# Four heads at once in the second and third attention, and a new order of all steps

**Profile.** One profiled execution on the slowest core, in us unless ns is written; L12 is line 12 of the kernel. 1 busy time (PEld: TensorE's weight loads), 2 busy tenths in 40 slices (PEclk: granted clock), 3 DMA queues, 4 the chain that ended last, 5 costly groups with the idle time before them and its releaser, 6 DMA issues.

```text
span 814.4 us, 14821 instructions
## 1 busy us (share of the span) xinstructions
PE 801.8 (98%) x5854; PEld 747.8 (92%) x5854; DVE 602.5 (74%) x1140; ACT 550.7 (68%) x1045; POOL 0.2 (0%) x4
## 2 busy tenths in 40 slices
PE   8999999999999999999999999999999999999997
PEld 8989899999999899988989999998899888888886
DVE  7999997989987995876657475866757667564664
ACT  7876876699977888767455465668866756553652
POOL 0000000000000000000000000000000000000000
PEclk9999999999999999999999999999999999999999
DMA  9533344665564544464837365444434657554451
GB/s 329 191 103 130 105 147 144 201 201 169 182 202 130 175 137 130 155 226 137 281 117 248 130 238 178 130 133 153 149 111 157 211 177 236 188 175 167 166 181 52
DMA packets 40676, 137.83 MB, mean 169 GB/s; under 512 B 4640, under 2 KB 6176, under 8 KB 40608
## 3 DMA queue, kind: packets, MB, share of 16 engines
q1 hardware_dynamic: 39600, 135.70, 50.0%
q10 hardware_dynamic: 1008, 1.20, 0.4%
HBM read 135.83 MB, written 1.05 MB: 168 GB/s over the span
## 4 chain that ended last, share of the span: by engine, by line
PE 88%; DVE 9%; ACT 1%; issue 1%; DMA 1%; ACTq 0%; DVEq 0%
PE bank L796 15%; PE bank L803 15%; PE bank L798 14%; PE bank L797 14%; PE bank L804 7%; PE bank L807 5%; PE bank L809 5%; PE bank L808 5%; DVE weights_lo L1753 2%; PE bank L1171 2%; DVE temp L1753 1%; DMA weights_raw<-stream_dram 1%; DVE arena L1753 1%; DVE operand L1753 1%; DVE temp L1756 1%
## 5 line engine op out<-in xcount | busy, mean ns | idle before, releaser
L1753 DVE TENSOR_TENSOR weights_lo<-weights_raw,weights_hi 128x1024 fp32r<-128x1024 f32 (+3 forms) x257 | 299.7, 1191 | 37.1 <-ACT weights_hi L1249 36.7
L796 PE MATMUL bank<-operand,weights_hi 128*128 128x256 f32 (+1 forms) x1092 | 313.5, 287 | 1.6 <-DVE weights_lo L1753 1.0
L798 PE MATMUL bank<-operand,weights_lo 128*128 128x256 f32 (+1 forms) x1092 | 309.5, 283 | 0.0
L797 PE MATMUL bank<-operand,weights_hi 128*128 128x256 f32 (+1 forms) x1092 | 309.1, 283 | 0.0
L1249 ACT ACTIVATE weights_hi<-weights_raw 128x1024 fp32r<-128x1024 f32 (+3 forms) x257 | 257.3, 1031 | 76.2 <-PE bank L798 34.6
L796 PEld LDWEIGHTS bank<-operand,weights_hi 128*128 128x128 f32 x1092 | 206.1, 189 | 7.6 <-issue 5.0
L798 PEld LDWEIGHTS bank<-operand,weights_lo 128*128 128x128 f32 x1092 | 206.2, 189 | 0.0
L797 PEld LDWEIGHTS bank<-operand,weights_hi 128*128 128x128 f32 x1092 | 205.8, 188 | 0.0
L803 PE MATMUL bank<-operand,weights_hi 128*128 128x512 f32 x512 | 180.1, 394 | 0.0
L804 PE MATMUL bank<-operand,weights_lo 128*128 128x256 f32 x512 | 143.6, 281 | 0.0
L803 PEld LDWEIGHTS bank<-operand,weights_hi 128*128 128x128 f32 x512 | 96.2, 188 | 21.3
(11 more groups left out here) (212 smaller groups left out, 791.8 us busy)
## 6 DMA issues: line engine op xcount, KB each, us to landing
weights_raw<-stream_dram SPq DMA_DIRECT2D x242, 512.0 KB, 4.3
weights_raw<-stream_dram SPq DMA_DIRECT2D x6, 384.0 KB, 3.5
temp<-memT_dram SPq DMA_DIRECT2D x8, 256.0 KB, 5.2
weights_raw<-stream_dram SPq DMA_DIRECT2D x6, 256.0 KB, 5.7
residual<-xT_dram SPq DMA_DIRECT2D x6, 136.0 KB, 5.5
constants<-consts_dram SPq DMA_DIRECT2D x1, 536.5 KB, 6.9
arena<-consts_dram SPq DMA_DIRECT2D x1, 512.0 KB, 4.3
out_dram<-arena SPq DMA_DIRECT2D x2, 256.0 KB, 2.5
```

The costliest lines, as they stand in the source:

```text
L796: e.matmul(to, w_h, x_h, start=start, stop=False, skip_group_check=True)
L797: e.matmul(to, w_h, x_l, start=False, stop=False, skip_group_check=True)
L798: return e.matmul(to, w_l, x_h, start=False, stop=stop, skip_group_check=True)
L1753: return e.tensor_tensor(to, a, b, op)
```

**Old kernel.**

- time, median of 3 runs: 816.03 us (815.88 to 816.26)
- span of the profiled execution: 814.4 us
- TensorE matmul busy: 801.8 us (98%), 5854 instructions
- VectorE busy: 602.5 us (74%), 1140 instructions
- ScalarE busy: 550.7 us (68%), 1045 instructions
- share of the chain that ended last: PE 88%, DVE 9%, ACT 1%

**Task.**

```python
def second_block(x, mem, ...):
    for layer in range(2):
        if layer == 0:
            z = _rmsnorm(x, a_norm_attn) @ a_w_in          # q, k, v, qm
            w = softmax(q0 @ k0) - lam * softmax(q1 @ k1)  # 6 heads, causal
            o_self = _rmsnorm(w @ v, a_subln) * (1.0 - lam_init)
        else:
            kv = _rmsnorm(x, kv_norm) @ w_kv
            z = _rmsnorm(x, b_norm_attn) @ b_w_in          # q, qm
            o_self = softmax(q @ k) @ v                    # 12 heads, causal
        o_mem = softmax(qm @ mk) @ mv                      # 4 heads, 256 keys
        x = x + concatenate([o_self, o_mem]) @ w_out
        x = x + square(relu(_rmsnorm(x, norm_mlp) @ w_up)) @ w_down
    return _rmsnorm(x, final_norm)
```

**Patch.** The memory heads and those of the last attention are finished in fours. Scores use four banks (3 to 6), the transposed probabilities go into the bank that held the head's own scores, and two pairs of heads lie side by side in bank 7, which is read with one copy of 512 columns instead of two of 256. The numbers of all steps, now also TensorE's, stand in `TIMES`, and all of them differ from before. ScalarE's first instruction, while it waits for weights, is a square root instead of a copy. Cut from the diff:

```diff
 TIMES = {
+    ("tensor", "scores"): (71.2, 71.4, 71.6, 71.8, 75.2, 75.4, 76.625, 76.75, 81.6, 81.8, 81.2, 81.4, 85.5,
+        85.667, 85.167, 85.333, 163.2, 163.4, 163.6, 163.8, 168.6, 168.8, 168.2, 168.4, 173.111, 173.222,
+        173.333, 173.444, 178.111, 178.222, 178.333, 178.444),
+    ("tensor", "values"): (76.125, 76.25, 76.375, 76.5, 170.2, 170.4, 170.6, 170.8, 173.556, 173.667, 173.778,
+        173.889, 178.556, 178.667, 178.778, 178.889, 182.2, 182.4, 182.6, 182.8),
...
-    ("scalar", "root"): (9.33, 13.18, 13.27, 31.5, 35.75, 73.33, 101.33, 167.33, 192.67),
+    ("scalar", "root"): (8.5, 13.667, 14.375, 33.333, 36.5, 73.5, 102.4, 167.333, 194.5),
-    ("scalar", "small"): (8.5,),
+    ("scalar", "small"): (9.5,),
-    ("vector", "rstd"): (8.75, 13.13, 13.07, 31.33, 36.25, 71.5, 99.5, 164.2, 191.5),
+    ("vector", "rstd"): (7.5, 12.333, 12.778, 32.25, 35.333, 72.5, 101.5, 164.333, 192.333),
-    ("vector", "small"): (4.5, 8.25, 8.5, 9.2, 40.2, 15.83),
+    ("vector", "small"): (4.333, 9.25, 12.444, 22.546, 44.5, 63.5),
...
-    def head(layer, kind, h, scored, turned, valued):
+    def head(layer, kind, h):
-        tensor(scored + 0.91, "scores", layer, kind, h)
+        tensor("scores", layer, kind, h)
...
-        if h % 2:
+        if h % 4 == 3:
             scalar("y_2", layer, kind, h)
             vector("y_2", layer, kind, h)
...
-                head(layer, "mem", h, i + 3 + h // 2, i + 6 + h // 2, i + 8 + h // 2)
+                head(layer, "mem", h)
...
-            for h, slots in enumerate(((8, 10, 12), (8, 10, 12), (9, 11, 13), (9, 11, 13),
-                                       (12, 14, 16), (12, 14, 16), (13, 15, 17), (13, 15, 17),
-                                       (18, 20, 21), (18, 20, 21), (19, 21, 22), (19, 21, 22))):
-                head(1, "moba", h, *(i + n for n in slots))
+            for h in range(12):
+                head(1, "moba", h)
...
+        def score_bank(h):
+            return 3 + h % 4
+        def turn_bank(kind, h):
+            return score_bank(2 * h if kind == "diff" else h)
+        def value_columns(h):
+            return slice(h // 2 % 2 * SEQ, (h // 2 % 2 + 1) * SEQ)
...
             def values(layer, kind, h):
-                p0, pt, o = DH * (h % 2), PT[pt_at(kind, h) % len(PT)], bank[7]
-                if p0 == 0:
+                p0, pt, o = DH * (h % 2), PT[pt_at(kind, h) % len(PT)], bank[7][:, value_columns(h)]
+                if h % 4 == 0:
                     take(7)
...
             def y_2(layer, kind, h):          # ScalarE; VectorE's in the same way
-                copy(op_hi[o][:, tile, 0:SEQ], bank[7][:, 0:SEQ], scale=1.0).then_inc(
+                copy(op_hi[o][:, tile:tile + 2, 0:SEQ], pair(bank[7][:, 0:512]), scale=1.0).then_inc(
...
-                    copy(cols[:, 21:22], EPS_COL, scale=1.0)
+                    e.activation(cols[:, 21:22], EPS_COL, ACT.Sqrt, bias=0.0, scale=1.0)
```

More of the change, by code:

```diff
@@ L85 @@
                ("a_in", 11), ("a_uq", 6), ("a_v", 12), ("a_in", 12), ("a_in", 13))
-HEADS_STEPS = ((4.5, 6.5, 7.5), (5.5, 7.55, 8.5), (6.55, 8.55, 9.5), (7.6, 9.55, 10.5), (8.6, 10.55, 11.5),
-               (9.6, 11.55, 12.5), (10.6, 12.55, 12.65), (11.6, 12.6, 12.7))
 def heads_banks():
@@ L222, in parts_of @@
     return "v" if w.kind in ("mem_k", "b_in") or w.kind == "in2" and w.m0 == 18 else "vs" if w.kind == "in2" else "vsf"
-SLOTS_0 = ((7, 9, 11), (8, 10, 12), (13, 15, 18), (14, 16, 19), (17, 19, 20), (18, 20, 21))
 TIMES = {
-    ("scalar", "root"): (9.33, 13.18, 13.27, 31.5, 35.75, 73.33, 101.33, 167.33, 192.67),
-    ("scalar", "row"): (9.67, 13.45, 13.55, 35.5, 37.5, 77.5, 73.67, 102.67, 167.67, 194.5),
-    ("scalar", "latent_hi"): (13.73, 13.64, 13.82, 15.2, 15.4),
-    ("scalar", "meta_latent"): (18.14, 15.8),
-    ("scalar", "small"): (8.5,),
[L236 to L258, removed]
[7 rows of a table removed]
-    ("scalar", "rotated_hi"): (13.91, 18.57, 22.12),
-    ("scalar", "second_sums"): (101.67, 102.33, 104.2, 104.6, 104.8, 106.33, 109.17, 109.5, 109.33, 109.83, 111.5,
[4 rows of a table removed]
-    ("scalar", "turned_residual"): (195.5, 198.5, 201.67, 203.75),
-    ("scalar", "square_out"): (251.67, 251.33),
-    ("vector", "total"): (0, 0, 0, 30.67, 0, 70.67, 97.8, 162.8, 190.33),
-    ("vector", "rstd"): (8.75, 13.13, 13.07, 31.33, 36.25, 71.5, 99.5, 164.2, 191.5),
-    ("vector", "rope_rows_a"): (10.6,),
-    ("vector", "latent_norm"): (13.4, 13.33, 13.47, 13.53, 13.6),
-    ("vector", "latent_rest"): (13.73, 13.67, 13.8, 15.17, 14.67),
-    ("vector", "small"): (4.5, 8.25, 8.5, 9.2, 40.2, 15.83),
[L280 to L307, removed]
[6 rows of a table removed]
-    ("vector", "finish"): (10.2, 10.8, 13.87, 10.4, 12.5, 14.33, 15.67, 20.89, 15.33, 16.4, 16.6, 16.2, 16.8,
[5 rows of a table removed]
-    ("vector", "add_up"): (99.25, 99.75, 103.33, 104.33, 104.67, 106.8, 107.5, 108.17, 108.33, 108.83, 109.5,
[4 rows of a table removed]
-    ("vector", "total_out"): (250.25, 249.5),
-    ("vector", "gain_out"): (250.5, 250.75),
@@ new lines @@
+    ("tensor", "mean"): (4.5, 7.5, 8.333, 30.5, 32.5, 69.5, 98.5, 161.5, 189.5),
+    ("tensor", "spread"): (5.5, 8.667, 9.5, 31.5, 33.5, 70.5, 99.5, 162.5, 191.5),
+    ("tensor", "mla_scores"): (15.5, 16.5, 17.667, 18.25, 19.2, 19.8, 21.333, 21.833),
+    ("tensor", "mla_turn"): (17.333, 18.5, 19.4, 20.5, 21.5, 22.333, 23.167, 23.5),
+    ("tensor", "mla_values"): (18.75, 19.6, 21.167, 21.667, 22.667, 23.333, 23.667, 23.833),
+    ("tensor", "scores"): (71.2, 71.4, 71.6, 71.8, 75.2, 75.4, 76.625, 76.75, 81.6, 81.8, 81.2, 81.4, 85.5,
+        85.667, 85.167, 85.333, 163.2, 163.4, 163.6, 163.8, 168.6, 168.8, 168.2, 168.4, 173.111, 173.222,
+        173.333, 173.444, 178.111, 178.222, 178.333, 178.444),
@@ new lines @@
+    ("tensor", "turn"): (73.5, 74.5, 75.6, 75.8, 76.875, 78.5, 84.5, 83.5, 87.5, 88.333, 166.5, 167.333, 165.5,
+        167.667, 171.5, 172.667, 172.333, 169.5, 177.5, 177.75, 177.25, 176.5, 179.5, 180.5, 181.667, 181.333),
+    ("tensor", "values"): (76.125, 76.25, 76.375, 76.5, 170.2, 170.4, 170.6, 170.8, 173.556, 173.667, 173.778,
+        173.889, 178.556, 178.667, 178.778, 178.889, 182.2, 182.4, 182.6, 182.8),
+    ("tensor", "diff_values"): (79.5, 80.5, 85.833, 86.667, 88.667, 89.5),
+    ("tensor", "sub_turn"): (86.333, 90.5, 91.5),
@@ new lines @@
+    ("tensor", "turn_residual"): (192.5, 194.5, 196.5, 198.5),
+    ("scalar", "root"): (8.5, 13.667, 14.375, 33.333, 36.5, 73.5, 102.4, 167.333, 194.5),
+    ("scalar", "row"): (10.25, 14.125, 14.75, 35.667, 38.5, 75.2, 74.5, 102.8, 167.667, 195.5),
+    ("scalar", "latent_hi"): (14.625, 14.5, 14.875, 16.333, 16.667),
+    ("scalar", "meta_latent"): (18.2, 17.429),
+    ("scalar", "small"): (9.5,),
+    ("scalar", "lambda_exp"): (26.75,),
+    ("scalar", "mla_softmax"): (19.5, 21.75, 24.077, 24.154, 24.538, 24.769, 26.5, 28.091),
@@ new lines @@
+    ("scalar", "mla_turned"): (22.667, 23.5, 24.231, 24.615, 25.5, 28.182, 28.364, 28.454),
+    ("scalar", "mla_y"): (24.308, 24.923, 24.846, 26.25, 28.546, 28.636, 28.818, 28.909),
+    ("scalar", "memory"): (27.5, 29.25, 29.5, 30.4, 47.667, 49.2, 50.5, 52.4),
+    ("scalar", "taps"): (41.333, 40.667, 42.5, 44.667, 47.333, 46.667, 51.5, 52.2),
+    ("scalar", "inputs"): (49.4, 52.6, 60.111, 60.333),
+    ("scalar", "inputs_root"): (55.333, 55.667, 60.556, 60.667),
+    ("scalar", "silu_gates"): (58.5, 61.5),
@@ new lines @@
+    ("scalar", "y_b"): (60.444, 60.222, 60.778, 60.889, 62.2, 62.8, 62.4, 62.6),
+    ("scalar", "softmax"): (75.8, 75.6, 77.25, 78.167, 79.8, 79.6, 81.429, 81.286, 87.714, 87.571, 87.286,
+        87.143, 90.556, 90.444, 90.778, 90.222, 168.25, 168.375, 168.5, 169.5, 174.583, 174.417, 174.25,
+        174.083, 180.125, 178.625, 178.875, 178.75, 182.4, 182.8, 183.429, 183.286),
+    ("scalar", "softmax_scale"): (76.5, 77.75, 78.333, 78.833, 168.75, 168.875, 168.625, 170.5, 174.75, 174.833,
+        174.917, 174.167, 181.167, 180.75, 180.875, 180.25, 182.6, 183.571, 183.857, 183.714),
@@ new lines @@
+    ("scalar", "turned"): (78.5, 78.667, 79.4, 79.2, 81.571, 82.5, 89.5, 89.25, 91.667, 92.4, 170.25, 172.75,
+        172.5, 172.25, 178.5, 178.375, 178.25, 174.667, 182.2, 181.833, 181.5, 181.667, 186.75, 185.5, 186.25,
+        186.5),
+    ("scalar", "y_2"): (81.143, 178.125, 180.625, 183.143, 187.5),
+    ("scalar", "diff_out"): (84.333, 86.333, 90.333, 90.889, 92.6, 93.5),
+    ("scalar", "sub_root"): (87.429, 92.2, 94.2),
+    ("scalar", "sub_scale"): (89.75, 92.8, 94.4),
+    ("scalar", "sub_turn"): (90.667, 94.6, 94.8),
@@ new lines @@
+    ("scalar", "evacuate"): (10.5, 10.75, 12.5, 13.333, 15.5, 17.286, 17.571, 23.75, 17.143, 17.714, 17.857,
[8 rows of a table added]
+    ("scalar", "rotated_hi"): (14.25, 18.6, 22.333),
+    ("scalar", "second_sums"): (101.5, 102.2, 102.6, 103.5, 105.667, 106.2, 106.6, 109.25, 109.5, 109.75,
[4 rows of a table added]
+    ("scalar", "turned_residual"): (197.333, 200.5, 201.6, 207.667),
```

(152 more changed lines are left out.)

**Forecast.** The prediction took TensorE to bound the kernel and summed 816.0 - 1.4 (start) - 2.4 (merged interruptions) = 812.2 us, range 807.5 to 816.8 us.

**After the run.** The kernel now needs 1.1% less time.

The changed kernel takes 807.28 us (806.73 to 807.92) against 816.14 us of the kernel before in the same comparison: ratio 0.9893, 95% interval 0.9879 to 0.9907.

What follows compares the result with a forecast made beforehand.

Steps and rivals of the forecast that it cites:

- That TensorE bounds the kernel, and that only its waits and interruptions count: Whole kernel: TensorE is busy nearly throughout the last attention; only removing its waits or interruptions of its projections pays.
- The start, 1.4 us: First norm: transposes wait 1.41 us for VectorE behind a square root's table load; loading early saves the whole 1.4 us.
- Twelve merged interruptions at 0.2 us, 2.4 us: Attentions: four heads at once instead of two remove 12 groups breaking into projections, about 0.2 us each, 2.4 us.
- The new order of the first network, nothing for certain, up to 2.4 us either way: First attention: reordering VectorE's steps may move the time by as much as 2.4 us either way; not in the sum.
- The other side, 6 us of new waits because four heads share one value bank: First attention: VectorE lacks slack, four heads await one value bank; TensorE waits some 6 us more, 818 us; slower 0.19.

**Why the prediction had the right side and half of the size.**

The main cause of the 8.9 us is that in the two attentions of the second network TensorE is interrupted less often for scores and values (11 times for 21, by the two traces), and no longer waits in these interruptions: they cost 5.6 us less. With that network put back to twos and its old order the kernel took 812.40 us, so 5.1 us of the gain are lost. The second cause is the new order of the first network: with that put back alone the kernel took 810.92 us, 3.6 us more than the changed kernel's 807.28 us. The halves add up to 8.7 us.

*That TensorE bounds the kernel, and that only its waits and interruptions count:* right. Both traces have 5854 products, and from the end of the last attention to the end of the program the lead stays at 8.4 us.

*The start, 1.4 us:* the mechanism was right, and it is not kept when it is done alone. With the square root's table loaded early and the small series moved, TensorE's wait fell by 1.45 us, but a projection 18 us later waited 0.62 us more for VectorE, and the kernel took 815.14 us for 816.01 us. The prediction had said itself that VectorE is nearly full in this stage, and yet counted the whole sum. The Trainium skill, "ScalarE: Activation LUTs", section "What ACT_TABLE_LOAD costs", gives 1283 ns for a load, and the trace agrees with 1.28 us. The same section of the Trainium skill adds a further drain of about 1380 ns, which does not show here: the load begins 0.02 us after the instruction ahead of it ends (24.44 and 24.46 us), and the square root 1.30 us after the start of the load (25.76 us).

*Twelve merged interruptions at 0.2 us, 2.4 us:* here the prediction failed, mostly in the price and in what it left out.

- The price was too low. It was read from two intervals, the one into a group (0.21 us for 0.12) and the one behind the first projection after it (0.22 for 0.12). The third, from the last product of the group to that first projection, was left out. Whole groups show it: a pair of scores, eight products, costs 1.06 us and a four, sixteen products, 1.81 us, so that two pairs cost 0.31 us more than one four. With five fours cut in pairs again, and the new banks kept, the cuts cost 1.53 us in the trace, 0.31 us each, and the kernel took 809.17 us, 1.9 us more than the changed kernel.
- The count was too high. Before, 21 interruptions held products of scores or values of 64 rows or columns (9 in the first attention, 12 in the last), after it 11 (5 and 6). That is ten fewer and not twelve: in the last attention the memory heads save no gap, since their values, which used to stand in gaps with scores, now have one of their own. Ten at 0.31 us are 3.1 us.
- The waits inside the old interruptions were not counted. In the last attention the second memory pair's scores waited 0.70 us, and a group with the same products as another one cost 3.06 us instead of 2.08 us:

```profile
559.10 0.28 PE L798 MATMUL bank<-operand,weights_lo 128*128 128x256 f32 x1
559.30 0.93 PE L1171 MATMUL bank<-arena 64*128 64x128 f32 x8
560.53 0.65 PE L1200 MATMUL bank<-temp,memory_keys_values 128*64 128x256 f32 x2 [0.29 <-DVE operand L1753]
...
562.39 0.28 PE L797 MATMUL bank<-operand,weights_hi 128*128 128x256 f32 x1
```

Against the other group its values started 0.36 us late, when VectorE had read bank 7. They then took 1.64 us instead of 1.02 us, because the second head's products, which in the other group run beside the first head's (their starts are 0.01 us apart), waited for ScalarE's copy of their probabilities until 561.1 us. Three smaller waits elsewhere in the two attentions cost 0.23, 0.20 and 0.19 us. Together these are 2.3 us of the 5.6 us; the other 3.3 us are the merging. The banks alone don't remove the waits: with the new banks and copies, but the old order, the kernel took 816.97 us, since one wait of 0.70 us went and others of 0.94 and 0.58 us came. Here it took the banks together with an order that fits them; the new order with the old banks was not run.

*The new order of the first network, nothing for certain, up to 2.4 us either way:* this was set to zero because VectorE has no slack there, and it was the third thing missed. VectorE did not get faster (busy 112.00 us of the 120 from 20 to 140 us, 112.53 before), but TensorE waits less for it (1.1 us from 20 to 142 us, 2.6 us before, the start's 1.41 us among them): it started 933 products from 20 to 140 us, 905 before. Of the 3.6 us, 0.9 us come with the start alone, so that 2.7 us come from the rest of the order. Some 1.1 us of that is a wait into the values' projection at 57 to 60 us, where 0.78 and 0.67 us between products became 0.13 and 0.23 us, the usual intervals. Which of the moved steps do this, and where the rest comes from, was not taken apart.

*The other side, 6 us of new waits because four heads share one value bank:* this did not come in the changed kernel, but it is near. With nine fours cut in two pairs, the projections of one unit of the stream between them, the kernel took 814.99 us, 7.7 us more, and some 5 us of that were waits of TensorE for steps that had been fed too late.

**What to carry to other kernels.**

Where one engine is busy in every stretch, price an interruption by a whole group: from the last piece of its stream before it to the second behind it, for one group and for a double one, and compare. A busy helper engine does not mean that its order is worth nothing: what it does first decides how long the bound engine waits, and here a new order was worth 3.6 us with the helper as busy as before. When buffers change, change the order with them: here the new banks with the old order gave nothing.

**What the runs showed of the hardware that was not expected.**

In these traces the fixed price goes with the shape of the products. Scores (64 of the array's rows) and values (64 of its columns) pay 0.31 us a group over their products. Transposes and differential values, which use the whole 128x128, pay nothing: three transposes interrupt for 0.33 us, six for 0.66 us and eight for 0.88 us, 0.11 us each. So the new order spreads its transposes over more places at no visible cost. In the trace with five cuts, a full-shape group:

```profile
260.50 0.28 PE L806 MATMUL bank<-weights_hi,operand 128*128 128x256 f32 x1
260.62 0.27 PE L1179 MATMUL bank<-constants,temp 128*128 128x128 f32 x1
...
260.94 0.27 PE L1183 MATMUL bank<-constants,temp 128*128 128x128 f32 x1
260.97 0.36 PE L804 MATMUL bank<-weights_hi,operand 128*128 128x256 f32 x1
```

The Trainium skill, "TensorEngine Tiling (Array Packing)", section "Key Properties", says that a change of the tiling mode drains the engine, with no figure. The 0.31 us for each group of half shapes among full ones is in line with that, but the shape was not changed by itself, so that the drain is not shown to be the cause.

The landing of the first weights differs from run to run: the second unit's first product started at 9.91 to 11.64 us in these profiles, with the same loads. Three of these kernels have the same steps on all engines up to there (the changed one and the two with cut fours), and their starts are 11.64, 11.00 and 10.43 us. A difference of about 1 us between two single traces can come from there.
